# Hybrid mixer: attention's chain tied to quarters of eight weight chunks, its exponentials in two of them, three places for the convolution's input tiles

**Profile.** One profiled execution on the slowest core, in us unless ns is written; L12 is line 12 of the kernel. 1 busy time (PEld: TensorE's weight loads), 2 busy tenths in 40 slices (PEclk: granted clock), 3 DMA queues, 4 the chain that ended last, 5 costly groups with the idle time before them and its releaser, 6 DMA issues.

```text
span 2728.8 us, 30557 instructions
## 1 busy us (share of the span) xinstructions
PE 2666.2 (98%) x12622; PEld 2172.7 (80%) x12626; DVE 1311.9 (48%) x1861; ACT 920.8 (34%) x1517; POOL 761.0 (28%) x628
## 2 busy tenths in 40 slices
PE   8999999999999999999999998999999999999999
PEld 7878887777777778888788666788888888888887
DVE  4344256566565544534524598463332554633323
ACT  4222234333344322422224344642222332422221
POOL 6563025564444567076700241000000000000000
PEclk9999999999999999999999998999999999999999
DMA  6554245443333354354433120133333323433332
GB/s 174 160 147 122 95 118 139 111 129 106 92 105 100 96 166 149 100 148 144 145 125 103 47 62 1 63 85 93 100 101 131 101 85 93 128 96 96 97 116 77
DMA packets 382379, 296.49 MB, mean 109 GB/s; under 512 B 15588, under 2 KB 335328, under 8 KB 382208
## 3 DMA queue, kind: packets, MB, share of 16 engines
q1 hardware_dynamic: 363632, 240.33, 29.8%
q0 software_dynamic: 17072, 52.64, 6.5%
q10 hardware_dynamic: 1536, 1.58, 0.2%
HBM read 290.79 MB, written 2.13 MB: 107 GB/s over the span
## 4 chain that ended last, share of the span: by engine, by line
PE 86%; DVE 8%; ACT 3%; POOL 1%; DMA 1%; issue 1%; SPq 0%; DVEq 0%; ACTq 0%; POOLq 0%
PE PS L410 18%; PE PS L411 17%; PE PS L413 15%; PE PS L488 7%; PE PS L490 7%; PE PS L489 7%; PE PS L415 2%; PE PS L447 1%; PE PS L449 1%; PE PS L448 1%; PE PS L940 1%; DVE WL L1651 1%; DVE SETS L1660 1%; PE PS L725 1%; PE PS L912 1%; ACT SETS L1031 1%
## 5 line engine op out<-in xcount | busy, mean ns | idle before, releaser
L410 PE MATMUL PS<-HH,WH 128*128 128x512 f32 x2248 | 901.3, 401 | 0.1
L411 PE MATMUL PS<-HL,WH 128*128 128x512 f32 x2248 | 878.9, 391 | 0.0
L413 PE MATMUL PS<-HH,WL 128*128 128x512 f32 x1967 | 769.4, 391 | 0.0
L1651 DVE TENSOR_TENSOR WL<-RAW,WH 128x1024 fp32r<-128x1024 f32 (+1 forms) x306 | 403.9, 1322 | 552.5 <-ACT WH L1031 552.0
L410 PEld LDWEIGHTS PS<-HH,WH 128*128 128x128 f32 x2248 | 424.7, 189 | 111.8 <-issue 26.8
L411 PEld LDWEIGHTS PS<-HL,WH 128*128 128x128 f32 x2248 | 424.7, 189 | 89.9 <-issue 5.5
L1031 ACT ACTIVATE WH<-RAW 128x1024 fp32r<-128x1024 f32 (+1 forms) x318 | 330.2, 1040 | 360.9 <-PE PS L415 301.8
L413 PEld LDWEIGHTS PS<-HH,WL 128*128 128x128 f32 x1967 | 371.3, 189 | 79.0
L2504 POOL TENSOR_SCALAR ADA<-ADA,CA 128x512 f32<-128x512 f32 x168 | 297.4, 1770 | 10.4 <-DMA ADA<-in_ada_w 2.8
L2501 POOL TENSOR_TENSOR ASUM<-ASUM,ADA 128x512 f32<-128x512 f32 x168 | 228.8, 1362 | 14.0
L1651 DVE TENSOR_TENSOR WLr<-RAWD,WHr 128x1024 fp32r<-128x1024 f32 x82 | 101.4, 1238 | 258.0 <-ACT WHr L1031 258.0
(11 more groups left out here) (358 smaller groups left out, 3280.8 us busy)
## 6 DMA issues: line engine op xcount, KB each, us to landing
ADA<-in_ada_w POOLq DMA_DIRECT2D x192, 256.0 KB, 3.2
RAW<-in_ffn_w_gate SPq DMA_DIRECT2D x88, 512.0 KB, 3.9
RAW<-in_ffn_w_up SPq DMA_DIRECT2D x88, 512.0 KB, 3.9
RAWD<-in_ffn_w_down SPq DMA_DIRECT2D x88, 512.0 KB, 3.5
RAW<-in_w_in SPq DMA_DIRECT2D x84, 512.0 KB, 4.0
RAW<-in_conv_w_in SPq DMA_DIRECT2D x24, 512.0 KB, 3.8
RAW<-in_attn_w_in SPq DMA_DIRECT2D x16, 512.0 KB, 3.8
RAW<-in_w_mlstm_branch SPq DMA_DIRECT2D x8, 512.0 KB, 4.1
```

The source lines that it names most:

```text
L410: pe.matmul(PS[:, b, :], wh[:, k, :], hi[:, k, :], start=k == 0, stop=False)
L411: pe.matmul(PS[:, b, :], wh[:, k, :], lo[:, k, :], start=False, stop=False)
L413: pe.matmul(PS[:, b, :], wl[:, k, :], hi[:, k, :], start=False, stop=False)
L1651: return v.tensor_tensor(out, x, y, op).then_inc(*tick("dve", *event))
```

**Timings so far.**

| | before |
|---|---|
| time, median of 3 runs (lowest to highest) | 2729.09 us (2725.72 to 2729.58) |
| profiled execution, its own time | 2730.6 us |
| its span | 2728.8 us |
| TensorE busy (PE) | 2666.2 us, 98% |
| VectorE busy (DVE) | 1311.9 us, 48% |
| ScalarE busy (ACT) | 920.8 us, 34% |
| PE in 700 to 750 us of the span | 49.05 us of 50 |
| PE in 650 to 700 us of the span | 41.87 us of 50 |
| PE in 450 to 500 us of the span | 46.49 us of 50 |

**Task.**

```python
def hybrid_mixer(h, ...):
    proj = h @ w_in                                   # (512, 1024) @ (1024, 10760)
    q_a, k_a, v_a, qk_m, v_m, o_m, i_pre, f_pre, g_a, g_m = split(proj)
    q_a, k_a = partial_rope(q_a), partial_rope(k_a)   # 12 heads of 128
    for g, (window, dilation) in enumerate(((128, 1), (512, 4), (2048, 16))):
        s = q_g @ k_g / sqrt(128), masked to the dilated causal window
        m = max(s); p = exp(s - m); l = sum(p); o = p @ v_g / l; lse = m + log(l)
    att = sum over g of softmax_over_g(lse) * o       # (512, 4 heads, 128)
    qk = silu(causal_depthwise_conv(qk_m, conv_w, conv_b))       # width 4
    hm = mlstm(split(qk), v_m, i_pre, log_sigmoid(f_pre))        # 4 heads of 256
    ml = sigmoid(o_m) * rmsnorm_per_head(hm) * head_g
    merged = sigmoid(g_a) * (att @ w_att_branch) + sigmoid(g_m) * (ml @ w_mlstm_branch)
    return merged @ w_out
```

**Patch.** The schedule's helper counts quarters: a projection chunk sets the count to 0 on TensorE, ScalarE, VectorE and GpSimd, and each step makes it 1 to 4. `to(q)` yields at least once and then until the count is q. The counts of plain `yield`s in the attention's generators become calls of `to`, so that TensorE does the scores of a head at the first quarter of the second chunk, the sums over near columns at the fourth quarter of the fourth, the way back at the fourth quarter of the sixth, and the transposes and products with V in the seventh and eighth. ScalarE does the near exponentials in one chunk and the far ones in the next. The products with V are issued after every second transpose, in two quarters. The mask and scale of the far scores is one instruction for each of two banks in the place of one over both. The convolution's input goes to three tiles in turn over all heads, in the place of one for each set, and its SiLU comes two steps later.

```diff
@@ -143,10 +143,18 @@
 class Behind:
 
 
+
     def __init__(self):
-        self.work, self.busy, self.order = [], [False] * 8, [5, 6]
+        self.work, self.busy, self.order, self.quarter = [], [False] * 8, [5, 6], 0
+
+    def to(self, quarter):
+
+        yield
+        while self.quarter != quarter:
+            yield
 
     def step(self):
+        self.quarter = self.quarter % 4 + 1
         for g in list(self.work):
             if next(g, self) is self:
                 self.work.remove(g)
@@ -316,6 +324,11 @@
     return m["PR"][:, n // 2, 256 * (n % 2):256 * (n % 2) + 256]
 
 
+def raw_tile(m, n):
+
+    return (m["SETS"][:, 0, 8, :], m["FG"][:, 0:T], m["FG"][:, T:2 * T])[n % 3]
+
+
 
 
 TURNS = [[(4 + a, 128 * (g - 1), g, a) for a in (0, 1) for g in (1, 2)],
@@ -399,6 +412,7 @@
 
     def fm(x, b):
         hi, lo, name = x
+        behind.quarter = 0
         i = at_i["chunk"]
         at_i["chunk"] += 1
         nk, wh, wl = plan[i][1], weight_part(m, "WH", i), weight_part(m, "WL", i)
@@ -603,6 +617,7 @@
         while len(tok) < 9:
             yield
         i0 = MIX + 1 + 9 * hd
+        yield from behind.to(1)
         for g in range(3):
             w.wait_ge(*at("rope", i0 + 3 * g))
             w.wait_ge(*at("rope", i0 + 3 * g + 1))
@@ -622,8 +637,8 @@
                                 start=True, stop=True)
         ins.then_inc(*tick("pe", "s far", hd))
         free[4] = free[7] = ("sm far", hd)
-        for _ in range(7):
-            yield
+        for q in (1, 1, 4):
+            yield from behind.to(q)
         b = yield from behind.bank()
         w.wait_ge(*at("spread", hd))
         clear(b)
@@ -632,10 +647,10 @@
                             start=True, stop=True)
         ins.then_inc(*tick("pe", "moved", hd))
         free[b] = ("moved read", hd)
-        yield
-        behind.leave(b)
-        for _ in range(3):
-            yield
+        yield from behind.to(1)
+        behind.leave(b)
+        for q in (1, 4):
+            yield from behind.to(q)
         b = yield from behind.bank()
         w.wait_ge(*at("parts", hd))
         w.wait_ge(*at("move"))
@@ -659,19 +674,23 @@
             free[b] = ("pt read", hd, n)
             behind.leave(b)
             yield
-            w.wait_ge(*at("pt read", hd, n))
-            if n == 0:
-                clear(7)
-            for j, (row, o, g, sb) in enumerate(turn):
-                out = PS[:, 7, row * P:(row + 1) * P] if row < 4 else PS[:, 7, row - 4:T:4]
-                ins = pe.matmul(out, SETS[:, s, 6 + g, sb * P:(sb + 1) * P], TS[:, n, j * P:(j + 1) * P],
-                                start=n + j == 0, stop=(n, j) == (3, 2))
-            ins.then_inc(*tick("pe", "pv", hd, n))
+            if n % 2 == 0:
+                continue
+            for k in (n - 1, n):
+                w.wait_ge(*at("pt read", hd, k))
+                if k == 0:
+                    clear(7)
+                for j, (row, o, g, sb) in enumerate(TURNS[k]):
+                    out = PS[:, 7, row * P:(row + 1) * P] if row < 4 else PS[:, 7, row - 4:T:4]
+                    ins = pe.matmul(out, SETS[:, s, 6 + g, sb * P:(sb + 1) * P], TS[:, k, j * P:(j + 1) * P],
+                                    start=k + j == 0, stop=(k, j) == (3, 2))
+                ins.then_inc(*tick("pe", "pv", hd, k))
+                yield from behind.to(4 if k < n else 1)
         free[7] = ("at", hd)
 
 
     def conv(i, tok):
-        for _ in range(3):
+        for _ in range(5):
             yield
         tok.append(i)
 
@@ -1261,29 +1281,28 @@
         while len(tok) < 9:
             yield
         near, far = small(m, "near"), small(m, "far")
-        for _ in range(4):
-            yield
+        yield from behind.to(1)
+        yield from behind.to(1)
         w.wait_ge(*at("mx near", hd))
         for tb in range(4):
             pr = weighed(m, tb)[:, 0:256 if tb else P]
             act(pr, pr, ACT.Exp, *(("ex near", hd) if tb == 3 else ()), bias=near[:, tb:tb + 1], accum_out=near[:, 4 + tb:5 + tb])
+        yield from behind.to(1)
         w.wait_ge(*at("mx far", hd))
         for n in range(4):
             pr = weighed(m, 4 + n)
             act(pr, pr, ACT.Exp, *(("ex far", hd) if n == 3 else ()), bias=far[:, n:n + 1], accum_out=far[:, 4 + n:5 + n])
-        for _ in range(3):
-            yield
-        b = yield from behind.bank()
-        yield
-        behind.leave(b)
-        yield
+        yield from behind.to(4)
+        b = yield from behind.bank()
+        yield from behind.to(1)
+        behind.leave(b)
+        yield from behind.to(1)
         part = small(m, "part")
         w.wait_ge(*at("part in", hd))
         act(part, part, ACT.Exp, "part", hd)
-        yield
-        yield
-        b = yield from behind.bank()
-        yield
+        yield from behind.to(4)
+        b = yield from behind.bank()
+        yield from behind.to(1)
         behind.leave(b)
         for n, turn in enumerate(TURNS):
             b = yield from behind.bank()
@@ -1294,29 +1313,32 @@
             act(TS[:, n, 0:c], PS[:, b, 0:c], ACT.Copy, "pt read", hd, n)
             behind.leave(b)
             yield
+            if n % 2:
+                yield from behind.to(4)
+                yield from behind.to(1)
         w.wait_ge(*at("pv", hd, 3))
         act(m["ATH"][:, hd, :], PS[:, 7, :], ACT.Copy, "at hi", hd)
         set_free[s] = [("pv", hd, 3)]
 
 
     def conv(s, i, dst, tok):
-        for _ in range(3):
+        for _ in range(5):
             yield
         w.wait_ge(*at("conv", i))
         act(dst, dst, ACT.Silu, "silu qk", i)
         tok.append(i)
 
-    raw_free = [None, None]
+    raws = []
 
     def ml_project(hd, s, tok):
         for c in range(4):
             i, b = fm(), side_bank()
             w.wait_ge(*at("mm", i))
             set_clear(s)
-            if raw_free[s] is not None:
-                w.wait_ge(*at("conv", raw_free[s]))
-            raw_free[s] = i
-            act(SETS[:, s, 8, :], PS[:, b, :], ACT.Copy, "ev", i)
+            if len(raws) > 2:
+                w.wait_ge(*at("conv", raws[-3]))
+            act(raw_tile(m, len(raws)), PS[:, b, :], ACT.Copy, "ev", i)
+            raws.append(i)
             behind.work.append(conv(s, i, SETS[:, s, c, :], tok))
         for c in range(2):
             i, b = fm(), side_bank()
@@ -2002,20 +2024,20 @@
         v.tensor_reduce(near[:, 0:4], PR[:, 0:2, :].rearrange("p g (h t) -> p (g h) t", h=2), AX.X, ALU.max,
                         negate=True).then_inc(*tick("dve", "mx near", hd))
         w.wait_ge(*at("s far", hd))
-        stt(PR[:, 2:4, :], PS[:, 4:8:3, :], SCALE, m["FMT"][:, 2 * T:3 * T].unsqueeze(1).to_broadcast([P, 2, T]), ALU.mult, ALU.add,
-            "sm far", hd)
+        stt(PR[:, 2, :], PS[:, 4, :], SCALE, m["FMT"][:, 2 * T:3 * T], ALU.mult, ALU.add)
+        stt(PR[:, 3, :], PS[:, 7, :], SCALE, m["FMT"][:, 2 * T:3 * T], ALU.mult, ALU.add, "sm far", hd)
         done()
         v.tensor_reduce(far[:, 0:4], PR[:, 2:4, :].rearrange("p g (h t) -> p (g h) t", h=2), AX.X, ALU.max,
                         negate=True).then_inc(*tick("dve", "mx far", hd))
-        for _ in range(4):
-            yield
+        yield from behind.to(1)
+        yield from behind.to(1)
         w.wait_ge(*at("ex near", hd))
         tt(spread.rearrange("p (t x a) -> p t x a", t=4, x=2),
            near.rearrange("p (x t) -> p t x", x=2).unsqueeze(3).to_broadcast([P, 4, 2, 4]),
            OF4.unsqueeze(1).unsqueeze(1).to_broadcast([P, 4, 2, 4]), ALU.mult, "spread", hd)
-        yield
-        b = yield from behind.bank()
-        yield
+        yield from behind.to(4)
+        b = yield from behind.bank()
+        yield from behind.to(1)
         w.wait_ge(*at("moved", hd))
         copy(moved, PS[:, b, 0:8], "moved read", hd)
         behind.leave(b)
@@ -2056,10 +2077,13 @@
         for tb in range(4):
             pr = weighed(m, tb)[:, 0:256 if tb else P]
             ts1(pr, pr, back[:, tb:tb + 1], ALU.mult, *(("pr near", hd) if tb == 3 else ()))
-        for _ in TURNS:
+        for n in range(len(TURNS)):
             b = yield from behind.bank()
             behind.leave(b)
             yield
+            if n % 2:
+                yield from behind.to(4)
+                yield from behind.to(1)
         low_part(m["ATL"][:, hd, :], PS[:, 7, :], m["ATH"][:, hd, :], ("at hi", hd), "at", hd)
         t.mark("dve", "AT", hd)
 
@@ -2072,14 +2096,15 @@
         for d in range(1, 4):
             done()
             stt(dst[:, d:T], raw[:, 0:T - d], wv[3 - d], dst[:, d:T], ALU.mult, ALU.add, *(("conv", i) if d == 3 else ()))
-        for _ in range(3):
+        for _ in range(5):
             yield
         tok.append(i)
 
     def ml_project(hd, s, tok):
         for which in range(2):
             for c in range(2):
-                behind.work.append(conv(s, side_fm()[0], which * 8 + hd * 2 + c, SETS[:, s, 8, :], SETS[:, s, 2 * which + c, :], tok))
```

(2 more changed lines are left out.)

**Forecast.** The prediction took TensorE, busy 98% of the span, to bound the kernel. Its terms, 15.7 + 6.5 + 2 - 4 = 20 us less on 2729, gave 2709 us, with a range of 2701 to 2721.

**Effect.** The kernel now needs 0.84% less time.

The changed kernel takes 2707.02 us (median of 4 runs, 2698.02 to 2709.49) beside 2729.31 us for the kernel before on the same chip. The ratio is 0.9916, with a 95% interval from 0.9904 to 0.9928: about 22 us less, inside the range that was forecast.

A forecast was written before the change was run, and what follows sets the result against it.

The forecast's parts named there:

- TensorE bounds the stretch, and standing time is what counts: Whole kernel: TensorE busy 98% of the span, so in the mixer its standing time and lower-clock time count.
- The chain's waits, 15.7 us: Attention: TensorE's waits of 10.9, 2.7 and 2.1 us, from VectorE's small steps being too close, should nearly all go.
- The clock, 6.5 us: After the longer waits, granted clock of 0.50, 0.51 and 0.84 lost 6.5 us; most returns without the waits.
- The convolution, "some 2 us": Ahead of token transposes: three input tiles free ScalarE from waiting for VectorE, saving some 2 of 7.5 us.
- What would remain, 4 us: Fourth head: VectorE, with convolutions and attention's maxima, lags; some wait ahead of the way back may remain, 4 us subtracted.
- The other side: All four heads: VectorE and ScalarE late, TensorE waits some 5 us at two places each, about 2755 us; slower 0.05.

**Why the prediction was right.**

**What was forecast and what came.** The forecast was 2709 us in a range of 2701 to 2721, and the time is 2707.02 us; the direction and the mechanism of the larger terms hold. The terms for the clock and for the convolution were too small, the second because it left out the SiLU, and the wait that remained stood in another place. By the profiles the terms come to 24.9 us where the forecast had 20, and the medians differ by 22.3 us, with the changed kernel's runs between 2698 and 2709 us: that the forecast is within 2 us is partly luck.

**TensorE bounds the stretch, and standing time is what counts.** Right. In the changed kernel's profile TensorE's waits in the attention and mLSTM stages fell from 24.1 to 9.7 us and the lower clock took 3.0 us in the place of 13.5; together 24.9 us, and by the starts of the same weight chunks the stretch is 24.0 us shorter.

**The chain's waits, 15.7 us, go nearly all.** Right for the sum, 14.9 us: 10.9 us ahead of the sums that go back and 2.1 us ahead of the scores are gone, and of 2.7 us ahead of the first sums 0.8 us stays. The reason given was that VectorE's small steps lay too close in front of TensorE's piece. For the 2.1 us that is a misreading: ahead of the scores TensorE waits for VectorE's rotary embedding of the head's tiles, and the later start of the scores took this wait away. For the 10.9 us the reason was tried by itself: the kernel before with four more steps (one chunk) ahead of the sums that go back lost all of that wait and took 2719.27 us beside 2727.72. But distance is enough for the first three heads only. In the fourth, 4.3 us came back ahead of a product with V. With the chain's part of the change (everything but the three input tiles and the later SiLU) the kernel took 2719.84 us, and the fourth head waited 4.8 us ahead of its first sums.

**Main cause.** The gain comes from two distances in program order that bring more together than one by one: a chunk or more between the small steps of the chain and TensorE's piece, and two further steps between a convolution and ScalarE's SiLU of it, with three tiles for the convolution's input (whether one would do was not tried). The convolution's part alone and the chain's part alone bring 0.27% each (ratio 0.9973 for each, 18.8 and 17.6 us of TensorE's waits left of 24.1), both together 0.84% (0.9916, 9.7 us left). They meet in the fourth attention head, behind which the convolutions run: there the chain's pieces on ScalarE stand behind its wait for a convolution. A plain count of four more steps in place of the ties to quarters, with the convolution's part, gave 2701.72 us, ratio 0.9906, and 8.8 us of waits. So neither the quarters nor the eight chunks are needed for the gain, and putting the exponentials back into one chunk left the time where it was, at 2702.63 us.

**The clock, 6.5 us.** Right in kind, short in size. Behind two of the long waits of the kernel before the granted clock had been at 0.50 and 0.51, the lower level of 1.2 GHz, and behind a third at 0.84; the forecast counted these in windows of 5 and 10 us, where the stretches of 50 us around them give 3.5 + 1.5 + 3.5 = 8.5 us. It left out the clock's fall behind a fourth wait, of 3.07 us at 891 us, which the change took away too. From 450 to 950 us the clock took 10.5 us less, and every fall behind a wait is gone. What stays in the changed kernel are two falls in which TensorE never stood, behind rows of 20 matmuls of 128x1 in the mLSTM heads, as many as before. Each of these takes some 1.7 us, by an estimate from the stretch of 5 us at 0.66, and whether it comes changes from profile to profile: it came behind 17 of the 32 such rows in the eight profiles of this case. Without them, the profiles with 17 to 24 us of waits lost some 7 to 10 us to the clock behind the waits, those with 9 to 10 us of waits none to 3.4 us.

**The convolution, "some 2 us".** This term was mis-sized. Ahead of the token transposes alone the wait fell by 4.0 us, from 7.5 to 3.5. And with the chain's part in place the convolution's part took all waits from 17.6 to 9.7 us and the ratio from 0.9973 to 0.9916. The prediction saw the three input tiles and looked for their effect on the transposes. It did not reckon with the SiLU two steps later: with three tiles and the SiLU at its old place the kernel took 2719.74 us (ratio 0.9960), and without either 2719.84 us (0.9973), with overlapping intervals, and ScalarE stood 10.22 us for one convolution with the next eviction and the exponentials of the fourth head behind it.

**What would remain, 4 us.** The prediction took off 4 us for a wait that would remain ahead of the sums that go back in the fourth head. The size came out, 4.5 us of new waits (4.2 + 0.3) beside the 0.8 us left of an old one, the place did not: 3.6 us stand in the second head, ahead of token transposes. Lines of TensorE, VectorE and GpSimd in the changed kernel there:

```profile
551.68 2.17 DVE L1679 TENSOR_SCALAR PR<-PR,SM 128x256 f32<-128x256 f32 x4
551.83 1.34 POOL L2526 TENSOR_TENSOR ASUM<-ASUM,ADA 128x512 f32<-128x512 f32 x1
552.53 0.95 PE L659 MATMUL PS<-SM,MOVE 128*128 128x4 f32 x8
553.95 1.40 DVE L1673 TENSOR_TENSOR TS<-TS,CS 32x512 f32<-32x512 f32 x1
...
557.55 1.21 DVE L1673 TENSOR_TENSOR WL<-RAW,WH 128x1024 fp32r<-128x1024 f32 x1
558.68 0.15 DVE L1673 TENSOR_TENSOR SM<-PS,C 128x16 f32<-128x16 f32 x1
558.98 0.52 PE L599 MATMUL PS<-C,SETS 128*128 128x128 f32 x3 [3.56 <-DVE SM L1673]
```

The sums that go back (L659) lie in one of the two shared banks of PSUM from 552.53 us on. VectorE reads them (SM<-PS,C) only at 558.68 us, behind the rotary embedding of another tile and the low part of a weight chunk, and the token transposes of the next quarter are handed that bank. The schedule frees a bank when its generator says so, not when it has been read. That this reading of the program is the cause was not tried by itself; the kernel without ties to quarters, where the two pieces do not meet, has no such wait. The trace also shows what sets the second head apart: GpSimd works beside VectorE there, on tiles of its own, and VectorE's pieces ahead of the read are longer. The four scalings of probabilities took 2.17 us where they took 1.14 us in each of the other heads, and the two larger pieces of the rotary embedding 1.40 and 1.63 us where the third head has 0.68 us for each: 2.7 us of the 3.56. A run without GpSimd's work was not made.

**The other side.** The feared case, VectorE and ScalarE late in all four heads and TensorE waiting 5 us at two places of each, did not come: at these two sums TensorE waits 0.8 us in all, and 4.8 us without the convolution's part. Its price of 2755 us was 2729 + 40 - 13.6, with nothing in it for the clock, against what it says.

**What to carry to other kernels.**

Where engines share one list of small pieces in program order, look for the wait of the engine that feeds the others' small steps, too. Moving TensorE's piece later removed 10.9 us of its waits, but a wait of the producer for a third engine (ScalarE's, 10.22 us for one convolution) had to be moved later as well, and either alone gave a third of the gain. In this kernel three tiles brought nothing that shows until the instruction that waits, the SiLU, stood behind the eviction that would use them. After spacing a chain out, look at who is handed its PSUM bank next; here 3.56 us stood there, by a reading of the program that was not tried. And look ahead of each fall of the clock in a trace: some follow a wait and go with it, others follow work of the kernel and stay.

**What the runs showed of the hardware.**

- A wait of TensorE did not cost the same clock each time. After 2.8 us of standing at 475 us the kernel before ran at 0.50 from 480 to 485 us; after 3.56 us of standing at 555 us the changed kernel ran at 1.00. The Trainium skill's page "TensorE: Matmul & The Clock Gate", section "What's actually happening", says that the array's clock falls to half when the engine has been idle; the first case agrees, the second shows that an idle time of that size need not bring it. With the same wait of 3.6 us in the same place, the changed kernel with its exponentials in one chunk had 0.66 from 560 to 565 us.
- The load of a function table on ScalarE took 1.28 us each time, and the SiLU or the exponentials started straight behind it. The Trainium skill, "ScalarE: Activation LUTs", section "What ACT_TABLE_LOAD costs", has about 1283 ns for the load, which agrees, and about 1380 ns of drain beside it, which does not show here: in the changed kernel the load at 669.78 us took 1.28 us, and the SiLU started at 671.08 us.
- The clock also falls without a wait: behind rows of 20 matmuls of 128x1, 2.3 us in which the profile has TensorE busy, the granted clock was 0.66 over 5 us in both kernels.
- VectorE's operations of one form differ widely: scaling 128x256 probabilities took 0.35 us in the middle and 1.45 us at most, in both kernels. In the changed kernel 23 of the 28 took 0.34 to 0.36 us, and each of the five longer ones, 0.76 to 1.45 us, ended some 0.15 us after the end of a GpSimd operation that had run beside it: the one from 551.95 to 553.32 us beside a GpSimd addition that ended at 553.17 us. The Trainium skill, "SBUF — State Buffer", section "Who interferes with whom", says that a VectorE instruction in a two-port mode and GpSimd share a pair of ports, which the one that issues first holds for its whole instruction while the other is blocked. The ends of these five agree with that; a scaling of 0.34 us at 493.39 us, beside a GpSimd operation from 492.18 to 494.27 us, does not. The cause was not tried.
